# Two-layer streaming encoder step: vector turn behind the x turns, fp32r high/low parts for the cumulation and for the accumulated squares

## What was changed

The transpose of the vectors comes after the five x turns instead of before the fourth; the fillers behind the x turns are regrouped, and 34 follow the vectors. L3 is split into L3H and L3L in fp32r, and the cumulation multiplies both with TRI in fp32r. For each sum of ACC, ScalarE copies ACC to SQH in fp32r, VectorE makes SQL as the difference, and TensorE multiplies ones with both, in fp32r.

```diff
@@ -403,9 +403,9 @@
         if layer == 0:
             for n, t in enumerate(X_ORDER):
                 if n == TT - 1:
-                    turn("vectors")
                     add("first_panel", sn=0)
                 x_jobs.append(turn("x", t=t, n=n))
+            turn("vectors")
             for c in range(KC):
                 add("split_x0", c=c, xs=take("xs"))
             add("first_panel", sn=1)
@@ -544,7 +544,7 @@
         xsq_of[layer + 1] = count["sq"]
     NSPLIT = count["split"]
     NPANEL = count["panel"]
-    GATE_STEPS = 8
+    GATE_STEPS = 9
     F_STEPS = 7
     DVE_CONSTS = 6 + sum(w - 1 for w in WINDOWS)
 
@@ -657,10 +657,11 @@
         U = place("U", [P, HC, UW], F32, a0 + 2 * MB)
         FQ = place("FQ", [P, HC, T], F32, a0 + 2 * MB)
         o_l3 = a0 + 2 * MB + HC * UW * 4
-        L3 = place("L3", [P, NT + PK, 96], F32, o_l3)
+        L3H = place("L3H", [P, NT + PK, 96], F32R, o_l3)
+        L3L = place("L3L", [P, NT + PK, 96], F32R, a0 + 4096)
         WP = place("WP", [P, HC, P], F32, o_l3)
         FP = place("FP", [96, L + PAST + LS], BF16, o_l3)
-        TRI = place("TRI", [P, L], F32, o_l3 + (NT + PK) * 96 * 4)
+        TRI = place("TRI", [P, L], F32R, o_l3 + (NT + PK) * 96 * 4)
         assert o_l3 + (NT + PK) * 96 * 4 + L * 4 <= o_hl
         ZQ = place("ZQ", [P, HC, T], F32, b0 + 2 * MB)
         o_cfv = b0 + 2 * MB + HC * T * 4
@@ -723,7 +724,7 @@
         recip_ready, probs_normed = sem("recip_ready"), sem("probs_normed")
         probs_turned, pt_ready, pv_done = sem("probs_turned"), sem("pt_ready"), sem("pv_done")
         vectors_loaded = sem("vectors_loaded")
-        x_right = sem("x_right")
+        x_right, acc_hi, acc_split = sem("x_right"), sem("acc_hi"), sem("acc_split")
         vec_loaded, mem_loaded, xin_loaded = sem("vec_loaded"), sem("mem_loaded"), [sem(f"xin{t}") for t in range(NT)]
         caches_loaded, hist_loaded, wp_loaded = sem("caches_loaded"), sem("hist_loaded"), sem("wp_loaded")
         fox_loaded, clf_loaded = sem("fox_loaded"), sem("clf_loaded")
@@ -1013,10 +1014,10 @@
                         gp.wait_ge(misc_done, marks["hist"] + 1)
                         gp.dma_start(CFV[:], ins["cache_fox_v"][0].rearrange("(t p) h d -> p t (h d)", p=P)).then_inc(fox_loaded, 16)
                         g.memset(SEL[:], 0.0).then_inc(sel_ready, 1)
-                        g.memset(TRI[:], 1.0).then_inc(sel_ready, 1)
+                        g.memset(TRI[:].bitcast(F32), 1.0).then_inc(sel_ready, 1)
                         gp.wait_ge(sel_ready, 2)
 
-                        g.affine_select(out=TRI[:], in_=TRI[:], compare_op=ALU.is_ge, fill=0.0, base=0,
+                        g.affine_select(out=TRI[:], in_=TRI[:].bitcast(F32), compare_op=ALU.is_ge, fill=0.0, base=0,
                                         pattern=[[1, L]], channel_multiplier=-1).then_inc(sel_ready, 1)
 
                         for j in range(3):
@@ -1257,6 +1258,8 @@
                     v = G_MEM + KC * s.layer + s.c
                     a.activation(MH[:, s.c], MTR[:, s.c], ACT.Copy, scale=VEC[:, v:v + 1]).then_inc(mh_ready, 1)
                 elif s.kind == "r":
+                    act.wait_ge(sq_free, s.s)
+                    a.activation(SQH[:], ACC[:], ACT.Copy).then_inc(acc_hi, 1)
                     act.wait_ge(misc_done, s.m + 1)
                     r_scale(act, a, s.m, s.r)
                 elif s.kind == "norm":
@@ -1595,6 +1598,10 @@
                     v.tensor_copy(X[:, HK:KC, s.t * P:s.t * P + n], src).then_inc(x_right, 1)
                 elif s.kind == "square" and s.g is None:
                     sum_squares(s.s, T, s.c == 0, ACC[:])
+                elif s.kind == "r":
+                    dve.wait_ge(acc_hi, s.r + 1)
+                    dve.wait_ge(sq_free, s.s)
+                    v.tensor_tensor(SQL[:, 0], ACC[:], SQH[:], ALU.subtract).then_inc(acc_split, 1)
                 elif s.kind == "square" and s.h is not None:
                     dve.wait_ge(sq_ready, s.s + 1)
                     dve.wait_ge(sqh_ready, s.h + 1)
@@ -1658,12 +1665,19 @@
                     v.tensor_tensor(LG[:, 5], LG[:, 5], LG[:, 2], ALU.subtract).then_inc(gate_steps, 1)
                     dve.wait_ge(gate_steps, 6)
                     v.scalar_tensor_tensor(LG[:, 0], y, 0.0, LG[:, 5], ALU.min, ALU.subtract).then_inc(gate_steps, 1)
-                    v.memset(L3[:], 0.0).then_inc(gate_steps, 1)
+                    v.memset(L3H[:].bitcast(F32), 0.0).then_inc(gate_steps, 1)
+                    v.memset(L3L[:].bitcast(F32), 0.0).then_inc(gate_steps, 1)
                     dve.wait_ge(gate_steps, GATE_STEPS)
                     dve.wait_ge(clf_loaded, 32)
+                    parts = [(slice(0, NT), LG[:, 0]), (slice(NT, NT + PK), CL[:])]
                     for j in range(3):
-                        v.tensor_copy(L3[:, 0:NT, 32 * j:32 * j + FH], LG[:, 0]).then_inc(gate_steps, 1)
-                        v.tensor_copy(L3[:, NT:NT + PK, 32 * j:32 * j + FH], CL[:]).then_inc(gate_steps, 1)
+                        for tiles, src in parts:
+                            v.tensor_copy(L3H[:, tiles, 32 * j:32 * j + FH], src).then_inc(gate_steps, 1)
+                    dve.wait_ge(gate_steps, GATE_STEPS + 6)
+                    for j in range(3):
+                        for tiles, src in parts:
+                            v.tensor_tensor(L3L[:, tiles, 32 * j:32 * j + FH], src, L3H[:, tiles, 32 * j:32 * j + FH],
+                                            ALU.subtract).then_inc(gate_steps, 1)
                 elif s.kind == "cumsum":
 
                     dve.wait_ge(misc_free, s.m + 1)
@@ -1891,8 +1905,11 @@
 
             def sum_of_squares(s):
                 misc_ready(s.m)
-                pe.wait_ge(sq_free, s.s)
-                sums(s.m, ONES[:].bitcast(F32), ACC, T)
+                pe.wait_ge(acc_split, s.r + 1)
+                for k, (lo, hi) in enumerate(halves(T)):
+                    t.matmul(MISC[:, s.m % 2, k, 0:hi - lo], ONES[:], SQH[:, lo:hi], start=True, stop=False)
+                    last = t.matmul(MISC[:, s.m % 2, k, 0:hi - lo], ONES[:], SQL[:, 0, lo:hi], start=False, stop=True)
+                last.then_inc(misc_done, 1)
 
             def y_turn(m, n, g):
 
@@ -1966,12 +1983,13 @@
                         pe.wait_ge(vec_loaded, 16 * 4)
                         pe.wait_ge(vectors_loaded, 16 * (len(VECTORS) - 4 + 4))
                         turn_blocks(s.m, [(ps[:, 0, 0:NVEC], VROW[:], NVEC)])
+                        turn_over(34)
                     elif s.name == "x":
                         pe.wait_ge(xin_loaded[s.t], 16)
                         n = P if s.t < TT else LS
                         src = XR[:, s.t] if s.t < TT else XRS[:]
                         turn_blocks(s.m, [(ps[:, k // 4, (k % 4) * P:(k % 4) * P + n], src[:, k * P:(k + 1) * P], n) for k in range(KC)])
-                        turn_over((12, 12, 8, 0, 20)[s.n])
+                        turn_over((12, 12, 16, 0, 0)[s.n])
                     elif s.name == "mem":
                         pe.wait_ge(mem_loaded, 16)
                         turn_blocks(s.m, [(ps[:, k // 4, (k % 4) * P:(k % 4 + 1) * P], MRAW[:, s.t, k * P:(k + 1) * P], P) for k in range(KC)])
@@ -2031,14 +2049,20 @@
                     sums(s.m, WP[:, s.c], PD[:, s.n % 2], T)
                 elif s.kind == "cumsum":
                     misc_ready(s.m)
-                    pe.wait_ge(gate_steps, GATE_STEPS + 6)
+                    pe.wait_ge(gate_steps, GATE_STEPS + 12)
                     pe.wait_ge(sel_ready, 6)
                     for k in range(TT):
-                        t.matmul(MISC[0:96, s.m % 2, 0, k * P:L], L3[:, k], TRI[:, 0:L - k * P], start=k == 0, stop=k == TT - 1)
+                        for part in (L3H, L3L):
+                            t.matmul(MISC[0:96, s.m % 2, 0, k * P:L], part[:, k], TRI[:, 0:L - k * P],
+                                     start=k == 0 and part is L3H, stop=k == TT - 1 and part is L3L)
                     n = PAST + LS
                     for k in range(PK):
-                        t.matmul(MISC[0:96, s.m % 2, 1, k * P:n], L3[:, NT + k], TRI[:, 0:n - k * P], start=k == 0, stop=False)
-                    t.matmul(MISC[0:96, s.m % 2, 1, PAST:n], L3[0:LS, TT], TRI[0:LS, 0:LS], start=False, stop=True).then_inc(misc_done, 1)
+                        for part in (L3H, L3L):
+                            t.matmul(MISC[0:96, s.m % 2, 1, k * P:n], part[:, NT + k], TRI[:, 0:n - k * P],
+                                     start=k == 0 and part is L3H, stop=False)
+                    for part in (L3H, L3L):
+                        last = t.matmul(MISC[0:96, s.m % 2, 1, PAST:n], part[0:LS, TT], TRI[0:LS, 0:LS], start=False, stop=part is L3L)
+                    last.then_inc(misc_done, 1)
                 elif s.kind == "scores":
                     two = s.two
                     if s.i < 2:
```

## The program it belongs to

```python
def rmsnorm(x, g):
    xf = x.astype(jnp.float32)
    y = xf * lax.rsqrt(jnp.mean(xf * xf, axis=-1, keepdims=True) + EPS)
    return (y * g.astype(jnp.float32)).astype(x.dtype)
...
    logf = jax.nn.log_sigmoid(z[..., 2 * FOX_WIDTH:].astype(jnp.float32) + b_f.astype(jnp.float32))
...
                if fox_past is None:
                    k_all, v_all, lf_all = k_new, v_new, lf_new
                else:
                    ...
                    lf_all = jnp.concatenate([fox_past[2].astype(jnp.float32), lf_new], axis=1)
                F_all = jnp.cumsum(lf_all, axis=1)
...
    for i in range(DEPTH):
        z = rmsnorm(x, g_mix[i]) @ w_in[i]
        ...
        x = x + jnp.concatenate([op, om], axis=-1) @ w_out[i]
        x = x + swiglu(x, g_ffn[i], w_gu[i], w_down[i])
```

## Baseline

| | |
|---|---|
| median of 3 runs | 1228.71 us (1228.28 to 1230.58) |
| the profiled execution's own time | 1228.78 us |
| its span | 1227.1 us |
| granted TensorE clock, mean | 0.997 |
| TensorE matmul busy | 1210.0 us (99%) |
| VectorE busy | 982.2 us (80%) |
| ScalarE busy | 650.0 us (53%) |
| GpSimd busy | 88.9 us (7%) |
| TensorE's share of the chain that ended last | 95% |

### One profiled run, no edit

The page is one execution under the profiler, slowest core; times in us unless marked ns, Lnnn a source line. Parts: engine busy times, 40 slices in busy tenths (PEclk is TensorE's granted clock), DMA queues, the critical chain, the costliest instruction groups (busy, mean ns, idle before and its releaser), DMA issues.

```text
span 1227.1 us, 23179 instructions
## 1 busy us (share of the span) xinstructions
PE 1210.0 (99%) x9026; PEld 1168.0 (95%) x9026; DVE 982.2 (80%) x1598; ACT 650.0 (53%) x1175; POOL 88.9 (7%) x124
## 2 busy tenths in 40 slices
PE   8999999999999999999999999999999999999997
PEld 7998999999999999999989986899999999999997
DVE  5767558999999999976765377557999999999972
ACT  5657335454555555555764377534555555555542
POOL 2000000001001001102001100000001001100103
PEclk9999999999999999999999999999999999999999
DMA  7343122236325334525443310122234433532622
GB/s 228 120 133 110 58 81 87 75 88 136 101 87 126 103 95 104 133 87 157 138 132 120 98 40 2 35 87 80 59 97 116 117 95 95 126 104 83 162 62 87
DMA packets 198012, 124.08 MB, mean 101 GB/s; under 512 B 6419, under 2 KB 190131, under 8 KB 197648
## 3 DMA queue, kind: packets, MB, share of 16 engines
q1 hardware_dynamic: 185792, 101.23, 28.0%
q0 software_dynamic: 11920, 21.30, 7.5%
q10 hardware_dynamic: 192, 0.06, 0.0%
HBM read 106.67 MB, written 7.94 MB: 93 GB/s over the span
## 4 chain that ended last, share of the span: by engine, by line
PE 95%; DVE 2%; ACT 1%; DMA 1%; issue 1%; POOL 0%; ACTq 0%; DVEq 0%; POOLq 0%
PE ACCP L1846 33%; PE ACCP L1867 25%; PE MISC L1867 23%; PE ACCP L1959 3%; PE ACCP L2112 3%; PE ACCP L2083 2%; PE MISC L2054 1%; PE MISC L2067 1%; PE MISC L1883 1%; PE MISC L1889 1%; PE MISC L2071 1%; DMA VROW<-in_k_norm_fox 0%; DVE WL L1432 0%; PE ACCP L1857 0%; PE MISC L2024 0%
## 5 line engine op out<-in xcount | busy, mean ns | idle before, releaser
L1101 ACT ACTIVATE WH<-RAW 128x1024 fp32r<-128x1024 f32 (+2 forms) x149 | 144.1, 967 | 139.5 <-PE ACCP L1846 120.6
L1119 ACT ACTIVATE EH<-SB 128x1024 fp32r<-128x1024 f32 (+1 forms) x116 | 112.5, 970 | 158.4 <-DVE SB L1457 72.2
L1432 DVE TENSOR_TENSOR WL<-RAW,WH 128x1024 fp32r<-128x1024 f32 (+2 forms) x148 | 166.1, 1122 | 18.4 <-ACT WH L1101 17.4
L1463 DVE TENSOR_TENSOR EL<-SB,EH 128x1024 fp32r<-128x1024 f32 (+1 forms) x116 | 128.7, 1110 | 6.1 <-ACT EH L1119 4.2
L1846 PE MATMUL ACCP<-XH,WH 128*128 128x288 f32 x512 | 111.7, 300 | 2.6 <-DVE XL L1578 2.6
L1846 PE MATMUL ACCP<-XH,WL 128*128 128x288 f32 x512 | 110.4, 298 | 0.0
L1846 PE MATMUL ACCP<-XL,WH 128*128 128x288 f32 x512 | 110.1, 297 | 0.0
L1867 PE MATMUL MISC<-BH,EH 128*128 128x288 f32 x360 | 106.7, 296 | 0.0
L1867 PE MATMUL ACCP<-BH,EH 128*128 128x288 f32 x360 | 106.6, 296 | 0.0
L1867 PE MATMUL MISC<-BL,EH 128*128 128x288 f32 x360 | 106.2, 295 | 0.0
L1867 PE MATMUL ACCP<-BL,EH 128*128 128x288 f32 x360 | 106.2, 295 | 0.0
(11 more groups left out here) (353 smaller groups left out, 3409.7 us busy)
## 6 DMA issues: line engine op xcount, KB each, us to landing
RAW<-in_w_gu SPq DMA_DIRECT2D x88, 512.0 KB, 4.3
RAW<-in_w_down SPq DMA_DIRECT2D x48, 384.0 KB, 3.9
RAW<-in_w_in SPq DMA_DIRECT2D x16, 512.0 KB, 4.9
RAW<-in_w_mem_kv SPq DMA_DIRECT2D x16, 512.0 KB, 3.7
RAW<-in_w_out SPq DMA_DIRECT2D x16, 512.0 KB, 3.9
X<-PC POOLq DMA_DIRECT2D x48, 144.0 KB, 2.8
RAW<-in_w_down SPq DMA_DIRECT2D x16, 256.0 KB, 2.7
RAW<-in_w_kv SPq DMA_DIRECT2D x8, 512.0 KB, 3.7
```

The costliest lines, as they stand in the source:

```text
L1101: a.activation(panel_in(WH, w % SPLIT_SLOTS, p), panel_in(RAW, p % RAW_SLOTS, p), ACT.Copy).then_inc(split_ready(w, True)[0], 1)
L1119: a.activation(EH[:, first:first + n, 0:nh], mixtures(s)[:, first:first + n, 0:nh], ACT.Copy).then_inc(block_hi, n)
L1432: v.tensor_tensor(panel_in(WL, w % SPLIT_SLOTS, p), panel_in(RAW, p % RAW_SLOTS, p), panel_in(WH, w % SPLIT_SLOTS, p), ALU.subtract).then_ ...
L1463: v.tensor_tensor(EL[:, first:first + n, 0:nh], mixtures(s)[:, first:first + n, 0:nh], EH[:, first:first + n, 0:nh], ALU.subtract).then_in ...
```

## A guess before measuring

TensorE was taken to bound the kernel, busy 1210.0 of 1227.1 us. Gains of 0.4 + 0.45 + 1.4 less 0.6 made 1.65 us, taken down to 1.5: 1227.2 us, 1225.0 to 1229.6 in 8 cases of 10.

## On the chip

The edit hardly moved the run time (+0.30%).

The changed kernel takes 1232.94 us (median of 8 runs, 1230.71 to 1234.92) against 1229.55 us for the kernel before (8 runs, 1228.28 to 1230.77): ratio 1.0030, 95% interval 1.0021 to 1.0039. It is slower by about 3.4 us.

What follows compares the result with a forecast made beforehand.

Steps and rivals of the forecast that it cites:

- The sum at the start of layer 1: Sum of ACC at the start of layer 1, as four fp32r matmuls: a gain of 0.45 us.
- The first sum: First sum of ACC: waits for copy and subtraction, about 1.6 us, yet ends at 30.25 instead of 30.65, 0.4 us gained.
- The clock: Behind the first sum's wait of up to 2.9 us: a clock fall loses 2 us; with lead stalls, 1229.5 us.
- The leads: The two lead sums: each loses an estimated 0.3 us to the chain of copy and subtraction.
- The cumulation: Matmuls of the cumulation, fp32 before: halving the passes saves 1.4 us, with the splits running long ahead.
- The beginning: Before the first product: X ready about 1.3 us sooner, 34 fillers keep 2.4 GHz; mostly swallowed at the first sum.

## Afterwards

### Why the prediction was wrong

The prediction was 1227.2 us, 1.5 us faster than the 1228.71 us known of the kernel before, in a range of 1225.0 to 1229.6; measured were 1232.94 us against 1229.55 us, 3.4 us slower. The main cause of the outcome is the wait that the split sums put before TensorE, above all at the start of layer 1. With the old sums put back the changed kernel took 1225.81 us, 7.1 us less; with the new sums alone the kernel before took 1235.83 us, 6.7 us more. With ScalarE's copy at the start of layer 1 moved ahead of the panel split, and nothing else changed, it took 1229.39 us: this one place is worth 3.55 us, as much as the whole loss. The split sums cost about twice that, and the rest of the change gains back 3.3 us. In the profiled executions the changed kernel ends 9.3 us behind the same kernel with the old sums: 2.70 us of it stand at the third product, behind the first sum (0.49 us of them already at the first product), and 5.63 us arise between the first product of layer 1 and the cumulation.

**The sum at the start of layer 1: the step that failed.** The prediction had it gain 0.45 us, by taking the difference of the matmuls alone, without placing the new copy in ScalarE's order. Every engine walks one list, and the copy stood behind the high split of the next weight panel, which cannot start before the running product ends. TensorE then waits for 1.06 us of split, 0.67 us of copy and 1.18 us of subtraction: 3.08 us, and behind them almost 6 us ran at the 1.2 GHz level in the profiled execution, which costs about 2.95 us. With the 0.45 us of matmul saved that makes 3.08 + 2.95 - 0.45 = 5.6 us, and between the landmarks around it (first product of layer 1, first matmul of the cumulation) the span grew 5.57 us. The Trainium skill says in "TensorE: Matmul & The Clock Gate", Architectural detail, that ScalarE and VectorE take their queues strictly first in, first out; the trace agrees: ScalarE stood idle for 2.81 us with ACC complete behind a split that was not ready.

**The first sum: right in mechanism, 0.4 us of gain missed.** The prediction had the first product start 1.3 us sooner at the full clock, TensorE stall up to 2.9 us at the sum, and the sum end at 30.25 us. Measured: 0.99 us sooner, clock 1.00, a wait of 2.75 us, and the next matmuls of the product went on at 30.70. The chain of copy and subtraction was priced right, 1.65 us from the last addition into ACC (28.44) to the sum (30.09) against 1.6 forecast, but that addition came only 0.98 us sooner than before (29.42). So there was no gain on the kernel before (30.65 had been reckoned for it).

**The clock: named for the first sum, not for layer 1.** The prediction gave 2 us to a fall of the clock behind the first sum, and 1229.5 us if it came. It fell there in the profiled execution (0.69 and 0.50 in the windows from 30 to 34 us) and cost 1.14 us: from 30.70 to the third product took 5.21 us, and 4.07 us where fillers had kept the clock. It fell behind layer 1 too, which had not been thought of, and cost 2.77 us there by the same comparison, a little under the 2.95 worked out above from the stretch at half clock. Small matmuls that fill both waits without shortening them took the kernel to 1231.04 us. By the medians the low clock is thus 1.9 us of the loss, but the executions of the two kernels overlap, and it does not fall every time: the kernel with the early copy had a wait of 2.74 us at the first sum and kept 1.00. The same page of the Trainium skill, What's actually happening, says that the chip's view of TensorE's activity runs free of the kernel, so that the same kernel meets the change of level at different points; the executions here agree in that the clock of one kernel varied, with mean clocks from 0.994 to 0.998 and spans of 1233.1 to 1229.0 us.

**The leads: right.** The forecast for the sums in the two lead products was 0.3 us of loss each, from the same chain of copy and subtraction. At each TensorE waits 0.47 us, and from the last addition into X to R the kernel loses 0.27 us (first: the lag grows from 1.15 to 1.42 us) and 0.26 us (second: 5.76 to 6.02 us).

**The cumulation: right.** The prediction had the fp32r matmuls of the high and the low part save 1.4 us against the fp32 ones. Measured were 1.35 us (3.42 us to 2.07 us), TensorE did not wait for the parts, and VectorE's six extra subtractions and the second memset disturbed nothing on TensorE.

**The beginning and the cumulation together** gain 3.3 us once the old sums are back. In the profiled execution of that kernel 1.53 us of it are there at the third product (33.21 against 34.74 us) and 1.35 us come from the cumulation; the rest, some 0.4 us, lies within what executions differ by. The first product started 1.48 us sooner and the old sum 1.60 us sooner (28.09 against 29.69). So the earlier start was kept, and what the full clock gives back went into a wait of 1.23 us for the last addition into ACC. The prediction's view that the early start and the better clock are mostly swallowed thus holds for the clock here, and for the start only with the split sums.

**What stays open.** No run has the new beginning alone or the split cumulation alone. How much the new beginning brings varies: with it the first product started at 15.43 to 17.37 us in four profiled executions, and the last of these is later than the 16.91 us of the kernel before. Nor is it shown that the 34 small matmuls behind the turn of the vectors bring the full clock of the first product: all four profiled executions with them had 1.00 there, but so had the one of the kernel with the old order and the new sums alone.

### What to carry to other kernels

When an operation is moved from the engine that bounds the kernel to two others, price the chain from the last input to the result, and place each new link in the order of its engine: what stands ahead of it, and what that waits for. A link that depends on nothing new should stand ahead of a step that waits for the end of the running product. And a wait on TensorE costs more than its length once the clock falls behind it (2.77 us more for the wait of 3.08 us here); 0.45 us of matmul saved cannot pay for that.

### What was not expected of the hardware

- Waits of 2.75 and 3.08 us on TensorE were followed by about 3.4 and 6 us at the 1.2 GHz level in the profiled execution of the changed kernel. A wait of 2.74 us was followed by a fall in the kernel before with the new sums alone (0.62 and 0.52 in the windows from 32 to 36 us) and left the clock at 1.00 in the kernel with the early copy. Idle time of 2.61 us ahead of the first product was followed by a fall in the kernel before, 2.50 us there with the new sums alone was not. Waits of 1.2 us (the old sum behind the new beginning) were followed by no fall in these traces.
- The same subtraction of 128x576 on VectorE took 0.76 us at the first sum, 1.18 us at the start of layer 1, and 1.64 us there in the kernel with the early copy. The panel's low split beside it took 1.60 us instead of 1.23 us, in the kernel before as well. GpSimd ran memsets and selects on SEL and TRI in that stretch; whether these slow VectorE was not tried.
- In eight executions of the changed kernel the mean clock ran from 0.994 to 0.998, and the span from 1233.1 to 1229.0 us with it, the longest spans at the lowest clocks.
